# Split products for the two largest tiles of the values, and a ring with two late slots

## The diff under test

For the two tiles of 512 and 384 columns the tokens and the attention weights are each written as a rounded float32r part (`hi`, on ScalarE) and a remainder (`lo`, on VectorE), and the product is hi·hi + hi·lo + lo·hi. The tiles of 256 and 128 columns stay float32. `xn_hi` lies in the room where two late slots were; `xn_lo` overwrites the tokens it comes from. Both steps of a pair send their split products first, then the float32 ones. The core of the diff:

```diff
-LATE = 4
+LATE = 2
+SPLIT = 2
+SPLIT_AFTER = {3: 0, 5: 1}
...
-    late = at("late", [LATE, SLOT], F, tok)
+    xn_hi, xn_lo = at("xn_hi", [SPLIT, D_MODEL], R, tok), at("xn_lo", [SPLIT, D_MODEL], R, tok + 32 * K)
+    late = at("late", [LATE, SLOT], F, tok + 16 * K)
...
+            def turned_weights_hi(kt, k):                                   # ScalarE
+                act.wait_ge(a_turned, QT * k + kt + 1)
+                w = TURNED_ROWS[kt]
+                A((a_sb_hi, a_sa_hi)[k][:, KEYS_AT[kt]:KEYS_AT[kt] + w], turned_bank(kt, k)[:, 0:w], ACT.Copy
+                  ).then_inc(a_hi_ready, 1)
+            def tokens_hi(kt):
+                act.wait_ge(z_step, KT + QT * (kt + 1))
+                A(xn_hi[:, kt, :], xs[:, kt, :], ACT.Copy).then_inc(xn_hi_ready, 1)
...
             sums_out("q_sa")
+            turned_weights_hi(0, 0)
+            turned_weights_hi(1, 0)
...
+                if s in SPLIT_AFTER:                                        # while the scores of k_sa run
+                    tokens_hi(SPLIT_AFTER[s])
...
                 weighted_out(2 * s - 1, 0)
+                if 3 <= s < 3 + SPLIT:
+                    turned_weights_hi(s - 3, 1)
...
             def turned_weights(kt, k):                                      # VectorE
...
+                if kt < SPLIT:
+                    dve.wait_ge(a_hi_ready, SPLIT * k + kt + 1)
+                    hi, lo = ((a_sb_hi, a_sb_lo), (a_sa_hi, a_sa_lo))[k]
+                    c = slice(KEYS_AT[kt], KEYS_AT[kt] + w)
+                    V.tensor_tensor(lo[:, c], turned_bank(kt, k)[:, 0:w], hi[:, c].bitcast(F), ALU.subtract
+                                    ).then_inc(a_ready, 1)
...
+            def tokens_lo(kt):
+                dve.wait_ge(xn_hi_ready, kt + 1)
+                V.tensor_tensor(xn_lo[:, kt, :], xs[:, kt, :], xn_hi[:, kt, :].bitcast(F), ALU.subtract
+                                ).then_inc(xn_lo_ready, 1)
...
             picked()
+            for kt in range(SPLIT):
+                tokens_lo(kt)
             row_maxima()
...
-            def weighted_step(d, k):
...
+            def weighted_steps(s, k):                                       # TensorE
...
+                for j in range(2):
+                    d = 2 * s + j
...
+                    for kt in range(SPLIT):
+                        o = STEP[j][:, P * kt:SEQ]
+                        c, r = slice(P * d, P * d + P), slice(KEYS_AT[kt], KEYS_AT[kt] + TURNED_ROWS[kt])
+                        mm(o, xn_hi[:, kt, c], hi[:, r], start=kt == 0)
+                        mm(o, xn_hi[:, kt, c], lo[:, r])
+                        mm(o, xn_lo[:, kt, c], hi[:, r])
+                for j in range(2):
+                    d = 2 * s + j
+                    for kt in range(SPLIT, QT):
+                        r = slice(KEYS_AT[kt] - SPLIT_KEYS, KEYS_AT[kt] - SPLIT_KEYS + TURNED_ROWS[kt])
+                        m = mm(STEP[j][:, P * kt:SEQ], xs[:, kt, P * d:P * d + P], whole[:, r], stop=kt == QT - 1)
+                    m.then_inc(au_done, 1)
...
-                    weighted_step(2 * s, k)
-                    weighted_step(2 * s + 1, k)
+                    weighted_steps(s, k)
```

More of the change, by code:

```diff
@@ L88 @@
 KEYS_AT = [0, 512, 896, 1152]
+SPLIT_KEYS = KEYS_AT[SPLIT]
 TURNED_ROWS = [SEQ - P * kt for kt in range(QT)]
@@ L138, in build @@
     ut = at("ut", [KT, OWN], F, region(4 * K))
-    at_sb = region(8 * K)
+    at_sb = region(8 * K + K // 2)
     expand_f, dist_f = at("expand_f", [QT, P], F, at_sb), at("dist_f", [SEQ], F, at_sb + 2 * K)
     kpos_i, kpos = at("kpos_i", [SEQ], I, at_sb + 4 * K), at("kpos", [SEQ], F, at_sb + 6 * K)
-    a_sb = at("a_sb", [SCORES], F, at_sb)
+    a_sb_hi, a_sb_lo = at("a_sb_hi", [SPLIT_KEYS], R, at_sb), at("a_sb_lo", [SPLIT_KEYS], R, at_sb + 4 * SPLIT_KEYS)
+    a_sb = at("a_sb", [SCORES - SPLIT_KEYS], F, at_sb + 8 * SPLIT_KEYS)
     silu = at("silu", [2, BANK], F, region(4 * K))
@@ L153, in build @@
     visible = at("visible", [SEQ], F, idx + 10 * K)
-    a_sa = at("a_sa", [SCORES], F, idx)
+    a_sa_hi, a_sa_lo = at("a_sa_hi", [SPLIT_KEYS], R, idx), at("a_sa_lo", [SPLIT_KEYS], R, idx + 4 * SPLIT_KEYS)
+    a_sa = at("a_sa", [SCORES - SPLIT_KEYS], F, idx + 8 * SPLIT_KEYS)
     bias_reg = region(6 * K)
@@ L160, in build @@
     o_sums = at("o_sums", [BANK], F, bias_reg)
-    kix_half = at("kix_half", [SEQ], F, region(2 * K))
+    kix_half = at("kix_half", [SEQ], F, idx)
     hide = at("hide", [P], R, region(K // 2))
@@ L219, in build @@
     sb_e, sb_v, sb_w = sem("sb_e"), sem("sb_v"), sem("sb_w")
-    a_turned, a_ready = sem("a_turned"), sem("a_ready")
+    a_turned, a_hi_ready, a_ready = sem("a_turned"), sem("a_hi_ready"), sem("a_ready")
+    xn_hi_ready, xn_lo_ready = sem("xn_hi_ready"), sem("xn_lo_ready")
     kix_gained, kix_halves, kix_half_ready = sem("kix_gained"), sem("kix_halves"), sem("kix_half_ready")
@@ L596, in turned_weights @@
             def turned_weights(kt, k):
-                dve.wait_ge(a_turned, QT * k + kt + 1)
                 w = TURNED_ROWS[kt]
-                V.tensor_copy((a_sb, a_sa)[k][:, KEYS_AT[kt]:KEYS_AT[kt] + w], turned_bank(kt, k)[:, 0:w]
-                              ).then_inc(a_ready, 1)
+                if kt < SPLIT:
[4 more added lines that the diff above has]
+                                    ).then_inc(a_ready, 1)
+                else:
+                    dve.wait_ge(a_turned, QT * k + kt + 1)
+                    c = slice(KEYS_AT[kt] - SPLIT_KEYS, KEYS_AT[kt] - SPLIT_KEYS + w)
+                    V.tensor_copy((a_sb, a_sa)[k][:, c], turned_bank(kt, k)[:, 0:w]).then_inc(a_ready, 1)
+            def tokens_lo(kt):
+                dve.wait_ge(xn_hi_ready, kt + 1)
+                V.tensor_tensor(xn_lo[:, kt, :], xs[:, kt, :], xn_hi[:, kt, :].bitcast(F), ALU.subtract
+                                ).then_inc(xn_lo_ready, 1)
             def index_gain():
@@ L909, in index_total @@
                                  ).then_inc(score_done, 1)
-            def weighted_step(d, k):
-                t = KT * k + d
-                if t == 0:
+            def weighted_steps(s, k):
+                if s == 0 and k == 0:
                     pe.wait_ge(qp_ready, 2 * KT)
                     pe.wait_ge(a_ready, QT)
-                if t == KT:
+                    pe.wait_ge(xn_lo_ready, SPLIT)
+                if s == 0 and k == 1:
                     pe.wait_ge(a_ready, 2 * QT)
[L918 to L923, removed]
+                hi, lo, whole = ((a_sb_hi, a_sb_lo, a_sb), (a_sa_hi, a_sa_lo, a_sa))[k]
+                for j in range(2):
+                    d = 2 * s + j
+                    t = KT * k + d
+                    if t >= 2:
+                        pe.wait_ge(au_ready, t - 1)
+                    for kt in range(SPLIT):
[10 more added lines that the diff above has]
+                    m.then_inc(au_done, 1)
             def output_step(d, k):
```

## What the kernel has to compute

```python
u = rms_norm(h, norm_gain)
q_sb, k_sb, v_sb, z_sb, q_sa, k_sa, v_sa, z_sa, q_ix, k_ix, w_ix, g_sb, g_sa = split(u @ w_in)
o_sb = stick_breaking_attention(q_sb, k_sb, v_sb)                       # 8 heads of 128, strictly causal
o_sa = indexed_sparse_attention(q_sa, k_sa, v_sa, q_ix, k_ix, w_ix)     # softmax over 128 chosen keys
y_sb = (o_sb * silu(z_sb)) @ w_branch_sb
y_sa = (o_sa * silu(z_sa)) @ w_branch_sa
h = h + (sigmoid(g_sb) * y_sb + sigmoid(g_sa) * y_sa) @ w_out
out = rms_norm(h, final_norm_gain)
```

## Baseline

| what | value |
|---|---|
| time, median of 2 runs | 473.22 us (473.05 to 473.4) |
| the profiled execution: its time, and the span of its slowest core | 472.85 us, 471.2 us |
| busy: TensorE, its weight loads, ScalarE, VectorE | 441.4, 234.6, 110.7, 75.6 us |
| moved by DMA | 149.44 MB, mean 317 GB/s |
| last run of TensorE's products in the chain of waits | from 439.40 us, for 24.21 us |
| granted TensorE clock, mean of the core | 0.994 |

### Profiler output for the unedited kernel

How to read it: one execution, slowest core, us unless ns; L and a number is a source line. 1 busy time by engine, 2 the same in 40 slices (tenths; PEclk the granted TensorE clock), 3 DMA queues, 4 the chain that set the end, 5 groups by cost and what they waited for, 6 DMA issues and landing times.

```text
span 470.7 us, 6411 instructions; the slowest of 8 cores (469.8 to 471.2 us)
## 1 busy us (share of the span) xinstructions
PE 441.4 (94%) x2472; PEld 234.6 (50%) x2472; DVE 75.6 (16%) x156; ACT 110.7 (24%) x181; POOL 5.7 (1%) x16
## 2 busy tenths in 40 slices
PE   1579999999999998999999999999999999989993
PEld 1554345545555433545555545666556656643331
DVE  1660100000000275881000011000000000011012
ACT  3721141222222642322222204121122111110100
POOL 3000000000000000000000000000000000000000
PEclk9989999999999999999999999999999999999997
DMA  7999999999999999999999999999999789889971
GB/s 214 321 345 337 342 337 343 338 310 349 334 340 341 338 340 343 327 339 340 343 347 342 343 303 341 343 342 343 340 339 330 271 288 286 274 252 326 345 277 45
DMA packets 21212, 149.44 MB, mean 317 GB/s; under 512 B 2624, under 2 KB 2624, under 8 KB 3264
## 3 DMA queue, kind: packets, MB, share of 16 engines
q1 hardware_dynamic: 20736, 148.51, 93.3%
q0 software_dynamic: 160, 0.52, 0.5%
q10 hardware_dynamic: 288, 0.01, 0.0%
HBM read 148.51 MB, written 0.52 MB: 317 GB/s over the span
## 4 chain that ended last, share of the span: by engine, by line
PE 88%; DVE 3%; issue 3%; DMA 3%; ACT 2%; DVEq 0%; SPq 0%; ACTq 0%
PE banks L778 82%; PE banks L847 3%; DMA xs<-x_all 3%; PE banks L828 1%; PE banks L864 1%; PE banks L816 1%; DVE xs L566 0%; ACT junk_x L330 0%; DVE xt L571 0%; DVE acc L634 0%; ACT L491 0%; ACT p_sb L400 0%; PE banks L951 0%; ACT qix L416 0%; DVE tmp L550 0%
## 5 line engine op out<-in xcount | busy, mean ns | idle before, releaser
L778 PE MATMUL banks<-raw,ut 128*64 128x512 f32 (+1 forms) x592 | 131.2, 578 | 0.0
L778 PE MATMUL banks<-xt,qp 128*128 128x512 f32 (+3 forms) x256 | 73.5, 440 | 0.0
L778 PEld LDWEIGHTS banks<-raw,ut 128*64 128x64 f32 x592 | 38.9, 137 | 64.6 <-issue 63.3
L778 PEld LDWEIGHTS banks<-xt,qp 128*128 128x128 f32 x256 | 42.2, 190 | 31.6 <-issue 22.3
L436 ACT ACTIVATE au<-banks,gain 128x512 f32<-128x512 f32 x32 | 22.0, 687 | 111.6 <-PE banks L778 111.6
L778 PE MATMUL banks<-a_sa,xs 128*128 128x512 f32 (+3 forms) x128 | 36.6, 439 | 0.0
L778 PE MATMUL banks<-a_sb,xs 128*128 128x512 f32 (+3 forms) x128 | 36.2, 436 | 0.0
L364 ACT ACTIVATE qp<-banks,gain 128x512 f32<-128x512 f32 x32 | 20.3, 684 | 64.2 <-PE banks L847 64.2
L376 ACT ACTIVATE mapped<-banks 128x512 f32<-128x512 f32 x32 | 19.1, 598 | 58.8 <-PE banks L778 58.8
L778 PE MATMUL banks<-raw,q 128*64 128x256 f32 x256 | 30.3, 379 | 0.0
L778 PEld LDWEIGHTS banks<-a_sb,xs 128*128 128x128 f32 x128 | 22.5, 191 | 14.0 <-issue 9.0
(11 more groups left out here) (139 smaller groups left out, 247.3 us busy)
## 6 DMA issues: line engine op xcount, KB each, us to landing
raw<-weights SPq DMA_DIRECT2D x120, 1024.0 KB, 25.9
late<-weights SPq DMA_DIRECT2D x16, 1024.0 KB, 16.1
xs<-x_all SPq DMA_DIRECT2D x4, 1024.0 KB, 13.0
raw<-w_kix SPq DMA_DIRECT2D x1, 640.0 KB, 20.0
xres<-x_res SPq DMA_DIRECT2D x1, 512.0 KB, 5.7
fgain<-fgain_in POOLq DMA_DIRECT2D x2, 256.0 KB, 11.3
y<-hg SPq DMA_DIRECT2D x2, 256.0 KB, 2.6
gain<-gain_in ACTq DMA_DIRECT2D x1, 8.0 KB, 5.9
```

The source lines that it names most:

```text
L778: return nc.tensor.matmul(out, a, b, start=start, stop=stop, skip_group_check=True)
```

## A guess before measuring

The prediction took TensorE to bound the kernel from about 360 us until the values end, with transfers close near the end. About 6 us gained over sixteen pairs, less about 2 lost to the shorter ring, net -4: 469.2 us, range 464 to 473.5.

## Timing with the edit

Faster: a run takes 0.63% less time than it did.

The changed kernel runs at 0.9937 of the time of the kernel before (95% interval 0.9924 to 0.995), about 470.3 us instead of 473.3, or 3.0 us less. In some executions of every kernel here one or more cores ran at a lower granted clock and the time was several per cent longer (516.03 us in one of the changed kernel's), and all times, ratios and traces compared here leave those out. The profiled execution took 469.58 us; its cores' spans lie between 463.1 and 468.0 us, where those of the kernel before lay between 469.8 and 471.2. The mean granted clock of the slowest core was 0.990 before and 0.996 after.

What follows compares the result with a forecast made beforehand.

Steps and rivals of the forecast that it cites:

- TensorE bounds the values: From about 360 us until the values end, TensorE is the limit, its products without a wait, transfers at 0.72 of their time.
- A pair of weighted steps gains 0.2 to 0.6 us, about 0.4: In the values, two large tiles fall from 3.0 to 3.2 us to 2.5 to 2.8; sixteen pairs give 6 us.
- The rest of a pair's round stays as it is: In the values, only the large tiles' gain was counted, about 0.4 us a pair, 6 us over sixteen pairs.
- The new work falls where ScalarE and VectorE have room: New copies on ScalarE and subtractions on VectorE fall where both have room; no time was added for them.
- Two slots less cost about 2 us: In the closing stage, two more transfers land about 6 us later, eat 6 us of slack, add 1.9 us: about 2 lost.
- The slack: At the kernel's end, 6 us between transfers and TensorE: last transfers near 457 us, last products ending at 463.6.
- The price of a transfer: In the closing stage, each further transfer of 1 MB costs 3.0 us, at 351 GB/s.
- The strongest way to the other side: In the values, single passes stand 0.43 us apart, load not hidden: 1.7 us more a pair, 500 us; thought unlikely.

## Review

### Why the prediction was nearly right, and which of its steps missed

The main cause, shown by runs: the split products take 7.2 us out of the values (the stage with the sixteen pairs of weighted steps), and the two missing ring slots take about 4.6 us of the gain back in the closing stage (the dense products after the values, 24 slots of weights), where TensorE then waits for weights. With a third late slot (one of those that join the ring once the scores are done) put back and the split products as they are the kernel ran at 0.9839 of the time before, while the change as made ran at 0.9937; the difference, 0.0098 of 473 us, is the 4.6. With three quarters of the output weights' transfers left out, so that no transfer could hold the end, it ran at 0.9843; by that ratio the split products alone are worth 7.4 us. The two slots taken from the kernel before alone lengthened its closing stage from 44.8 to 47.0 to 48.3 us. The prediction had 6 us gained, 2 us lost and 469.2 us; measured was 470.3 us, inside its range of 464 to 473.5. Both the gain and the loss were larger than forecast, and their errors partly cancel: that the time came out within 1.1 us is in part luck.

- **TensorE bounds the values.** Right. TensorE ran there without waiting for weights in both traces, and when the products gave up time the stage grew shorter, from 138.7 to 131.5 us.
- **A pair of weighted steps gains 0.2 to 0.6 us, about 0.4.** The mechanism was right and the size somewhat low. The measured gain is 0.47. The forecast took a pair to cost the 4.58 us of its record; from start to start it was 4.41. The large tiles took 3.0 us as float32, as estimated, and 2.54 us split, at the good end of 2.5 to 2.8. The step that missed is that a pass of 384 columns could not fall much under its 191 ns weight load: these passes started 0.17 to 0.18 us apart. The loads themselves follow each other at that distance though each is recorded as 0.19 us long (the weight loads of the changed kernel, start and length):

```profile
304.79 0.19 PEld L818 LDWEIGHTS banks<-a_sb_lo,xn_hi 128*128 128x128 f32 x1
304.97 0.19 PEld L818 LDWEIGHTS banks<-a_sb_hi,xn_lo 128*128 128x128 f32 x1
305.15 0.19 PEld L818 LDWEIGHTS banks<-a_sb_hi,xn_hi 128*128 128x128 f32 x1
```

- **The rest of a pair's round stays as it is.** It got a little shorter too. A whole round, with its dense slot, its output steps and a turn of weights, went from 313.91 - 305.50 = 8.41 us to 312.12 - 304.26 = 7.86 in the chains of the two kernels, 0.55 less, of which the weighted steps give 0.47. The other 0.08 lies between the start of the output steps and the next pair's first product: 313.75 - 311.52 = 2.23 us before and 311.87 - 309.72 = 2.15 after; why was not tried. Sixteen times 0.55 is 8.8 us, more than the 7.2 measured.
- **The new work falls where ScalarE and VectorE have room.** This holds for the copies and subtractions, which TensorE waited for nowhere in the values, not for the new order of the products. Both steps of a pair now end together at its end. In the first pair ScalarE has the softmax's exponents and a table load between the two results it has to copy out, and TensorE waited for it twice, for the exponents 0.44 us and for the second copy 0.91, and as long within 0.1 us on every core. TensorE's timeline of the changed kernel, then ScalarE's:

```profile
285.40 1.09 PE L818 MATMUL banks<-raw,au 128*64 128x128 f32 x16 [0.44 <-ACT p_sa L448]
287.40 1.09 PE L818 MATMUL banks<-raw,au 128*64 128x128 f32 x16 [0.91 <-ACT au L456]
```

```profile
282.53 0.69 ACT L456 ACTIVATE au<-banks,gain 128x512 f32<-128x512 f32 x1 [14.92 <-PE banks L818]
...
285.27 1.28 ACT L535 ACT_TABLE_LOAD   x1
286.57 0.69 ACT L456 ACTIVATE au<-banks,gain 128x512 f32<-128x512 f32 x1
```

  Before, the first copy could start 282.70 - 280.18 = 2.52 us after the pair's first product, while the second step was still in the array, and TensorE waited for neither; now it starts after 282.53 - 279.07 = 3.46. The first pair's round grew from 8.41 us to 9.36, with 1.35 us of waits in it, while the others shrank: that is why the gain stays behind the 8.8.
- **Two slots less cost about 2 us.** The mechanism was right: after the values 14.5 to 14.8 MB had still to be moved on four cores of the changed kernel and 12.3 to 12.6 MB on two of the kernel before, two slots' worth less. The loss was more than twice as large, 4.6 us by the times, and this is the term that moved the result: the closing stage grew by 1.8 to 5.0 us, by 2.9 on the mean of the cores, and the time is that of the slowest core. The forecast was added up from transfers that land 6 us later, a slack of 6 us, and 1.9 us for the last slot's products. The first held on the mean of the cores: the last slot was complete 45.5 us after the start of the closing stage instead of 40.0, which is 5.5 later. The slack is the term that failed: it was put too large. The forecast let the last transfers of the kernel before land at 457 us, as DMA was busy for 0.73 of the stretch from 450, and set that against the products' end at 463.6. On core 5 DMA still moved bytes after 458 (columns as in the earlier trace rows):

```profile
457.50:458.00 0.50, 0.50 (x6) 0.20 (x4) 0.40 (x2) 0.24 (x1) 0.00 (x0) 1.00 0.39 164
458.00:458.50 0.50, 0.50 (x5) 0.14 (x2) 0.46 (x1) 0.48 (x2) 0.00 (x0) 1.00 0.04 16
```

  In the trace a slot's semaphore rises by 16 counts that come one after another, and products that wait for the slot start about 0.1 us after the sixteenth. For the last slot on core 5 that count came at 458.8 us, and its products began at 461.7. That is 2.9 us of slack before them, 2.8 on the mean of the cores, where the forecast's figures leave 463.6 - 1.9 - 457 = 4.7. On the slowest core, core 2, more came on top. Of each of its last three slots the sixteenth count came 2.0 to 2.3 us after the fifteenth (of the last slot at 458.2 after 456.2; its products began at 458.31), and DMA was nearly idle at the end:

```profile
455.50:456.00 0.50, 0.14 (x2) 0.17 (x4) 0.00 (x0) 0.00 (x0) 0.00 (x0) 1.00 0.09 33
456.50:457.00 0.50, 0.50 (x5) 0.17 (x2) 0.00 (x0) 0.00 (x0) 0.00 (x0) 1.00 0.08 33
457.50:458.00 0.50, 0.29 (x2) 0.00 (x0) 0.00 (x0) 0.00 (x0) 0.00 (x0) 1.00 0.04 16
458.00:458.50 0.50, 0.19 (x2) 0.22 (x4) 0.00 (x0) 0.00 (x0) 0.00 (x0) 1.00 0.00 0
```

  On core 0, whose closing stage was 3.1 us shorter, the last slot's two last counts came together at 453.5. So the late counts are, as an estimate from these times, about 2.0 of the 3.1 us. The rest goes with a lower rate right after the values: 305, 288, 323 and 324 GB/s (5 us each) on core 2, and 334, 308, 357 and 326 on core 0. The price of a transfer, which the forecast took from 351 GB/s, is not what failed, as its 6 us stand against 5.5; the rate was below that in both kernels, 298 to 321 GB/s on the eight cores in the 20 us after the values before, and 310 to 347 in the changed kernel. The steps in the ring's length show the slack as well: with 14 slots in all (three late ones) the closing stage is within 0.4 us of the kernel before, and below that each slot costs about a transfer, 2.8 us from 14 to 13 and 3.5 us from 13 to 12 on the mean of the cores.
- **The strongest way to the other side, a weight load that is not hidden.** It did not happen. Passes of 512 columns with one shape started 0.23 to 0.24 us apart, as the indexer's float32r products had in the kernel before, and not 0.43.

The Trainium skill says in "FP8 and Floating Point Precision", TensorE Precision Notes, that true float32 takes four passes through the array. Four passes at the measured 0.235 and 0.175 us would be an estimate of 3.28 us for the two large tiles of a pair; the trace has 3.01, 8% less, so it agrees roughly. The Trainium skill, "TensorE: Matmul & The Clock Gate", Back-to-back issue gap, puts an isolated product of 512 columns at 216 ns and sustained ones at 131 ns. The trace stands near the first, with 0.23 to 0.24 us at a granted clock of 1.00, and the second is not seen here.

### What to carry to other kernels

When SBUF for a faster product is paid with slots of a prefetch ring, the price is read at the end of the stream: compare when the last slot is complete and when its products begin, and reckon one transfer for each slot beyond that slack, on the slowest core and not on the one you happened to look at. A busy share over a long stretch does not tell when the last bytes land. Here the slack paid for one slot and not for two: one slot put back, in 8 KB per partition of SBUF that were dead by then, took the kernel from 0.9937 to 0.9839. And where products are regrouped, look at what the engine that empties their banks has between two results.

### What the runs showed of the hardware that was not expected

Single-pass float32r products of 384 columns, each with a weight load of 128 columns, kept a pace of 0.17 to 0.18 us although each load's record is 0.19 us long, so the length of a load's record is not a lower bound for the pace. And cores that run the same program differed in how soon a slot was complete. On the slowest core of the changed kernel's trace the last of the 16 counts of a slot's semaphore came 2.0 to 2.3 us after the fifteenth in each of the last three slots, and over the 20 us after the values DMA moved 310 GB/s there and 331 on another core. The closing stage, which had agreed within 0.1 us on all cores while TensorE set the end, spread over 3.2 us once the transfers did (46.6 to 49.8). What made those transfers slower on some cores was not tried.
